# A decoder layer on eight cores: PSUM bank pairs taken in turn in the mixer, all folded products copied by ScalarE, the last pooling blocks a slot sooner, another tile order in the output projection and another ScalarE order ahead of the MLP

## The chip, the cores and the metric

One Trainium2 chip with eight cores. Each core computes one half sequence (2048 tokens) of one of four batch entries, in one launch, with no exchange between cores. The metric is the device time in microseconds of the slowest core.

## The reference, cut to what matters

Each token vector has 2048 channels. The layer is three sub-layers, each `x <- LayerNorm(alpha*x + f(x))`:

```python
# 1. hybrid mixer
proj = x @ w_in                       # 2048 -> pool 1024 | lru 1024 | gate 1024
y_pool = multiscale_pool(u_pool, w_pool, b_pool, pool_scale)   # windows 2/4/8/16
h = rg_lru(causal_depthwise_conv(u_lru, conv_w, conv_b), w_a, b_a, w_x, b_x, lam)  # scan over time
y = concatenate([y_pool, h * gelu(u_gate)]) @ w_out
# 2. cross-attention into 256 memory tokens, 4 heads of 512
q, k, v = x @ w_q, mem @ w_k, mem @ w_v
y = softmax(q k^T / sqrt(512)) v @ w_o
# 3. MLP
y = square(relu(x @ w1)) @ w2         # hidden 8192
```

The queries are never computed. For each head the kernel multiplies `w_q` by `k^T` (a block it calls `m`, so that scores are `x @ m`) and `v` by `w_o` (`vo`). These 2 x 8 products are the "folded products" of the change. They are made during the mixer, copied from PSUM into SBUF as bf16, and stored in DRAM (`m_s`, `v_s`) until attention loads them.

## The kernel before, in words

**Order of the work.** A core makes two passes of 1024 tokens. A pass is mixer, `project_out`, `attention`, `mlp`. Every engine runs its own hand-written program, in order, and the programs meet only in semaphores: `tensor_program`, `scalar_program`, `vector_program`, `gpsimd_program` (which issues the weight loads, f32 in DRAM to bf16 in SBUF) and `sync_program` (which issues stores, the residual rows `xtok` and the LayerNorm parameters).

**The mixer.** `mixer_ops` yields the order that TensorE and ScalarE both follow. Pass 0 has 24 slots: the recurrence needs the state of the first half of the sequence, so the 8 channel blocks are run for two earlier stretches of 1024 tokens and then for the pass's own. Pass 1 has 8. Slot s holds these blocks, each for 1024 tokens:

- `P` (`proj_in`): lru block s, 32 matmuls of 128x512 into two PSUM banks. ScalarE copies it to SBUF (`u_out`), VectorE runs the convolution over it (`conv`: four passes, then a cast into `B`).
- `K` (`kv`), pass 0 only, 32 of them, four for each head, first for `m` then for `vo`. Parts 0 and 1 make keys or values in one bank each, copied by ScalarE (`kt_out`). Parts 2 and 3 are the folded products: four groups in four banks, copied out one bank at a time. `ACT_FOLDS` gives the copies of 27, 30 and 31 to ScalarE (`fold`); the other 13 are made by VectorE (`fold_one`, line 1087), most of them one copy behind each pass of the convolution of the same slot.
- `G` (`gates`): two gate products of lru block s-1, two banks each. ScalarE does two tanh, two exp and a square root over them, with two table loads; VectorE then does two products and the scan (`scan`, line 1072).
- `H` (`gate_in`), 8 a pass: input of the gelu gate, 32 matmuls. `U` (`pool_in`), 8 a pass: input of the pooling, 32 matmuls and in pass 0 a halo product of 16 columns in another bank; VectorE sums it (`sums`). `M` (`pool_map`), 4 a pass, the last one inside `project_out`.

**PSUM.** There are eight banks in four pairs (`PD`). Before a block writes, `take` waits for the last reader of the bank. In the kernel before, the banks are fixed by hand: `P` has banks 0 and 1, `G` has 2, 3 and 4, 5, and a folded product has 6, 7, 4, 5. The second gate product of a slot therefore goes into the banks in which the third and fourth group of the fold just before it lie.

**Weights.** Slabs of 1 MB (in bf16) go through a ring in `RG`: four places in pass 0's mixer, six after it. GpSimd's queue issues the loads in the order `ORDER`, each when the last reader of the slab before it in its place (`BEFORE`) is done. Places 4 and 5 are free after the last `U` of pass 0 (`m_pu.at(0, 7)`), and the first two slabs of `w_out` go there, behind the slab of `K` 31.

**Output projection.** `project_out` makes 32 tiles (cb, t): 4 column blocks by 8 token tiles. The first six of `lagged_order` are begun in six banks with 13 of 16 contraction steps (line 636), then wait for the last pieces of the mixer. Before the first matmul, TensorE waits for four slabs of `w_out`, those of column blocks 0 and 1. VectorE adds each tile to the residual rows, so the first add of each t waits for the load of `xtok`, which SyncE's queue issues after the last store of a folded product and after the last scan. The loads of rows 6 and 7 stand behind the last `pool_map`.

**Before the MLP.** ScalarE casts normalised rows, TensorE transposes them (line 608), ScalarE copies them into `X` (`xT_out`), and the first half of the MLP's first product (line 707) starts when rows 0 to 3 are there. `rstd` is the scale of a row's LayerNorm on ScalarE, and waits for that row's statistics on VectorE.

## Time and profile before

| | us |
|---|---|
| timed runs, median (lowest, highest) | 3444.57 (3118.13, 3554.56) |
| profiled execution | 3117.78 |
| its span on the slowest core | 3116.2 |
| TensorE matmul busy | 2908.6 (93%) |
| VectorE busy | 1105.2 (35%) |
| ScalarE busy | 854.2 (27%) |

The profile is one execution, shown for core 3; the spans of the other cores are 3103.6 to 3116.2 us. Times in rows are microseconds from the start of the span. The mixer of pass 0 takes the first 583 us. "PEclk" is the clock granted to TensorE as a share of full speed; "PEld" is TensorE's weight load, which runs beside the matmuls. In a row of instructions, what stands in brackets is how long the engine was idle before it and who ended that.

### The profile page before, as it was taken

The page shows a single profiled execution, that of the slowest core. Times are in us where ns is not written, and L with a number is a line of the kernel's source. Part 1 is how long each engine was busy: PE and PEld are TensorE (multiplying, and loading weights), DVE is VectorE, ACT ScalarE, POOL GpSimd, SP SyncE. Part 2 cuts the span into 40 slices and gives each one's busy share as a digit, 9 for nine tenths or more (in the row PEclk, how much of TensorE's full clock was granted, in tenths as well). Part 3 has the DMA queues.
Part 4 walks back from the last instruction along what each step waited for, and adds up shares of the span by engine and source line. Part 5 has one row for each costly group of instructions (what it writes and reads, how often), then busy time and mean ns, then how long its engine had stood idle before and what let it go on. Part 6 is the DMA issues. An engine that isn't in the chain of part 4 may idle for free.

```text
span 3116.2 us, 35542 instructions; the slowest of 8 cores (3103.6 to 3116.2 us)
## 1 busy us (share of the span) xinstructions
PE 2908.6 (93%) x14144; PEld 1359.9 (44%) x14144; DVE 1105.2 (35%) x1387; ACT 854.2 (27%) x1054; POOL 177.2 (6%) x268
## 2 busy tenths in 40 slices
PE   5778888699899999999999999999899999999997
PEld 2444444344444444444444444444444444444443
DVE  3765455356730100101103768567401001001025
ACT  3554444315342021021020156043420220210213
POOL 1000000000000000000000000000000000000005
PEclk9888999799999999999999999999999999999998
DMA  9997665852335444343436644622263434433432
GB/s 156 162 152 134 120 112 112 168 169 82 82 70 93 81 83 76 67 86 68 88 75 125 171 83 73 197 82 68 69 108 74 85 59 81 88 75 68 85 65 108
DMA packets 49234, 311.77 MB, mean 100 GB/s; under 512 B 7088, under 2 KB 8368, under 8 KB 13488
## 3 DMA queue, kind: packets, MB, share of 16 engines
q0 software_dynamic: 38112, 254.89, 44.3%
q1 hardware_dynamic: 10960, 54.61, 4.7%
q8 instruction: 116, 1.90, 0.2%
q14 instruction: 46, 0.38, 0.0%
HBM read 522.40 MB, written 25.17 MB: 176 GB/s over the span
## 4 chain that ended last, share of the span: by engine, by line
PE 84%; DVE 6%; issue 3%; DMA 3%; ACT 3%; DVEq 0%; POOLq 0%; POOL 0%; ACTq 0%
PE pd L593 38%; PE pd L707 29%; PE pd L443 13%; DVE A L999 3%; DMA RG<-wall 2%; PE pd L489 1%; ACT A L766 1%; PE pd L636 1%; DMA H<-xpk 1%; DVE A L1072 1%; PE pd L508 1%; PE pd L608 1%; ACT L766 0%; ACT H L766 0%; DVE st L1159 0%
## 5 line engine op out<-in xcount | busy, mean ns | idle before, releaser
L593 PE MATMUL pd<-RG,H 128*128 128x512 bf16 x5440 | 1183.8, 380 | 12.9 <-DVE A L999 12.9
L707 PE MATMUL pd<-X,RG 128*128 128x512 bf16 x4096 | 891.8, 380 | 12.9 <-ACT X L766 12.9
L593 PEld LDWEIGHTS pd<-RG,H 128*128 128x128 bf16 x5440 | 532.5, 98 | 655.9 <-issue 22.1
L707 PEld LDWEIGHTS pd<-X,RG 128*128 128x128 bf16 x4096 | 401.5, 98 | 497.9 <-issue 20.0
L1002 DVE TENSOR_TENSOR A<-A,pd 128x512 f32<-128x512 f32 x192 | 131.8, 686 | 1092.9 <-PE pd L593 1092.9
L766 ACT ACTIVATE pd<-pd 128x1024 f32<-128x1024 f32 (+1 forms) x152 | 132.9, 874 | 1250.9 <-PE pd L707 1250.9
L999 DVE SCALAR_TENSOR_TENSOR A<-A,pd 128x512 f32<-128x512 f32 x192 | 130.8, 681 | 461.7 <-PE pd L593 397.7
L1258 POOL DMA_DIRECT2D RG<-wall x208 | 110.9, 535 | 2635.5 <-PE pd L593 1056.9
L443 PE MATMUL pd<-X,RG 128*128 128x512 bf16 x1024 | 233.1, 389 | 0.0
L443 PE MATMUL pd<-RG 128*128 128x512 bf16 x768 | 180.3, 397 | 2.9 <-DMA RG<-wall 2.9
L766 ACT ACTIVATE H<-pd 128x1024 bf16<-128x1024 f32 (+2 forms) x184 | 167.8, 912 | 38.1 <-PE pd L443 21.0
L443 PEld LDWEIGHTS pd<-X,RG 128*128 128x128 bf16 x1024 | 102.8, 100 | 129.4 <-issue 14.9
L766 ACT ACT_TABLE_LOAD x80 | 102.6, 1283 | 157.1 <-DVE mv L1164 105.4
L1159 DVE BATCH_NORM_STATS2 st<-A 128x6 f32<-128x512 f32 x192 | 133.2, 694 | 20.1 <-DVE A L999 0.9
L999 DVE SCALAR_TENSOR_TENSOR A<-A,ppar 128x1024 f32<-128x1024 f32 x96 | 123.1, 1282 | 8.4 <-DVE A L999 0.5
L443 PEld LDWEIGHTS pd<-RG 128*128 128x128 bf16 x768 | 77.5, 102 | 102.3 <-issue 21.9
L593 PE MATMUL pd<-RG,X 128*128 128x512 bf16 x512 | 114.5, 382 | 0.0
L766 ACT ACTIVATE A<-pd 128x1024 f32<-128x1024 f32 (+1 forms) x56 | 53.7, 959 | 219.7 <-PE pd L443 198.3
L999 DVE SCALAR_TENSOR_TENSOR A<-A,rs,RG 128x2048 f32<-128x2048 f32 x40 | 94.1, 2351 | 42.0 <-ACT rs L766 36.2
L999 DVE SCALAR_TENSOR_TENSOR A<-A 128x1024 f32<-128x1024 f32 x64 | 78.3, 1224 | 68.2 <-ACT A L766 64.5
L443 PE MATMUL pd<-H,RG 128*128 128x512 bf16 x256 | 67.6, 428 | 34.5 <-DMA RG<-wall 24.4
L999 DVE SCALAR_TENSOR_TENSOR A<-A,mv,RG 128x2048 f32<-128x2048 f32 x40 | 94.1, 2352 | 5.1 <-DVE mv L1164 1.4
(90 smaller groups left out, 1359.1 us busy)
## 6 DMA issues: line engine op xcount, KB each, us to landing
RG<-wall POOLq DMA_DIRECT2D x208, 1024.0 KB, 9.7
A<-xtok SPq DMA_DIRECT2D x16, 1024.0 KB, 20.5
RG<-lnp SPq DMA_DIRECT2D x12, 1024.0 KB, 7.0
RG<-m_s POOLq DMA_DIRECT2D x8, 1024.0 KB, 9.2
RG<-v_s POOLq DMA_DIRECT2D x8, 1024.0 KB, 6.1
out_tok<-A SPq DMA_DIRECT2D x8, 1024.0 KB, 3.9
out_tok<-A SPq DMA_DIRECT2D x16, 512.0 KB, 3.1
H<-xpk POOLq DMA_DIRECT2D x4, 1024.0 KB, 25.3
```

Of the source, the lines that this page charges most:

```text
L443: ins = e.matmul(bank(b + tt), lhsT=lhs(k), rhs=rhs(k)[:, tt * 512:(tt + 1) * 512], start=(k == 0), stop=(k == nk - 1))
L489: ins = e.matmul(bank(b)[:, dc * 256:(dc + 1) * 256], lhsT=s[:, k * 256 + dc * 128:k * 256 + dc * 128 + 128], rhs=mem_at(i, k, 0, 256), st ...
L508: ins = e.matmul(bank(b), lhsT=kt_at(i, dc)[:, mh * 128:(mh + 1) * 128], rhs=s[:, dc * 1024 + cc * 512:dc * 1024 + cc * 512 + 512], start= ...
L593: ins = e.matmul(bank(b), lhsT=lhs(n), rhs=rhs, start=(n == 0), stop=(n == nk_each * len(blocks) - 1))
L608: ins = e.transpose(bank_b(b)[:, c * 128:(c + 1) * 128], Bq[h][:, c * 128:(c + 1) * 128], ident[:, :])
L636: ins = e.matmul(bank(BANKS["out", p, cb, t]), lhsT=Hv[:, k, t * 128:(t + 1) * 128], rhs=w[:, (k % 8) * 512:(k % 8) * 512 + 512], start=(s ...
L707: ins = e.matmul(bank(b), lhsT=s[:, k * 256 + o:k * 256 + o + 128], rhs=Xv[:, k, half * 512:(half + 1) * 512], start=(k == 0), stop=(k == ...
L766: return e.activation(out=out, in_=in_, func=func, **kw)
L999: return e.scalar_tensor_tensor(out=out, in0=in0, scalar=scalar, in1=in1, op0=op0, op1=op1)
L1002: return e.tensor_tensor(out=out, in0=in0, in1=in1, op=op)
L1159: e.bn_stats(out=st[:, t, cb * 6:cb * 6 + 6], in_=xft(t)[:, cb * 512:(cb + 1) * 512]).then_inc(*v_st.up("s", li, p, cb, t))
L1258: e.dma_start(out=dst, in_=src).then_inc(*s.up(*key, by=16))
```

## The change

In both mixers the banks are no longer written down with each block: `mixer_ops` hands out the four bank pairs in turn (`pair`). A block of parts 0 and 1 shares a pair, a fold takes two pairs, `G` and `M` take two, the halo product takes the pair that comes next. All copies of folded products are made by ScalarE, behind `u_out` and ahead of the tanh of the same slot; `fold_one` and its calls in `conv` and in VectorE's `mixer` are gone. `U` 7 of pass 0 moves from slot 23 to slot 22, beside `U` 6. `project_out` waits for the two slabs of column block 0 alone, and `lagged_order` makes six tiles of block 0 first. In `mlp`'s ScalarE part the copy `xT_out(1, p, 3)` comes before `rstd(1, p, 4)`, and the scales of rows 5 to 7 come after the activations of c = 1, 3, 5.

```diff
...
-                ("K", f, (6, 7, 4, 5) if f % 4 >= 2 else (6,) if f % 2 == 0 else (7,)) for f in _l]
-         22: [("U", 6, 6), ("M", 1, (2, 4))], 23: [("U", 7, 6), ("M", 2, (2, 4)), ("K", 27, (6, 7, 0, 1))],
+         22: "U6 U7 M1", 23: "M2 K27", 24: "K28 K29 K30 K31"}
-ACT_FOLDS = (27, 30, 31)
...
+    def pair():
+        turn[0] += 1
+        return 2 * ((turn[0] - 1) % 4)
...
+            if kind == "K" and i % 4 < 2:
+                if i % 4 == 0:
+                    shared[i + 1] = pair()
+                    ops.append((kind, i, (shared[i + 1],)))
+                else:
+                    ops.append((kind, i, (shared[i] + 1,)))
+            elif kind == "K":
+                a, b = pair(), pair()
+                ops.append((kind, i, (a, a + 1, b, b + 1)))
+            elif kind in ("G", "M"):
+                ops.append((kind, i, (pair(), pair())))
+            elif kind == "U":
+                b = pair()
+                ops.append((kind, i, (b, 2 * (turn[0] % 4))))
+            else:
+                ops.append((kind, i, (pair(),)))
...
         def lagged_order():
-            return ([(0, 0)] + [x for t in range(1, 8) for x in ((0, t), (1, t - 1))] + [(1, 7)]
-                    + [(2, 0), (2, 1), (2, 2)] + [x for t in range(3, 8) for x in ((3, t - 3), (2, t))]
-                    + [(3, 5), (3, 6), (3, 7)])
+            return ([(0, t) for t in range(6)] + [(1, 0), (1, 1), (0, 6), (1, 2), (0, 7)] + [(1, t) for t in range(3, 8)]
+                    + [(2, 0)] + [x for t in range(1, 8) for x in ((2, t), (3, t - 1))] + [(3, 7)])
...
-                    hold(b, 1, FOLD_SEM[i], i, n)
+                    hold(b, 1, a_fold, i, n)
...
-                for name in (("out", p, 0, 0), ("out", p, 0, 1), ("out", p, 1, 0), ("out", p, 1, 1)):
+                for name in (("out", p, 0, 0), ("out", p, 0, 1)):
                     ring_wait(name)
...
-                    if n == 0:
+                    if n == 0 and i >= 4:
                         e.wait_ge(*d_stg[i % 2].at(i - 4))
...
                         if f[1] % 4 < 2:
                             kt_out(f[1])
-                        elif f[1] in ACT_FOLDS:
+                        else:
                             fold(f[1])
...
+                xT_out(1, p, 3)
                 rstd(1, p, 4)
-                xT_out(1, p, 3)
                 for c in range(12):
                     if c in (2, 4, 7, 9):
                         t = 4 + (2, 4, 7, 9).index(c)
                         cast(1, p, t)
-                        if t < 7:
-                            rstd(1, p, t + 1)
                     relu2(p, 0, c, 0)
+                    if c in (1, 3, 5):
+                        rstd(1, p, 5 + c // 2)
...
-                    stt(xc, sv(OU, ui, 13 + k, T), col(pp, cw + k), xc, ALU.mult, ALU.add).then_inc(*v_conv.up(g, k))
-                    piece()
...
-                e.tensor_copy(out=Bq[g % 2][:, :], in_=xc).then_inc(*v_conv.up("cast", g))
-                piece()
...
-            def fold_one(i, n):
-                e.wait_ge(*m_kv.at(i, n))
-                if n == 0 and i != 2 and i != 3:
-                    e.wait_ge(*d_stg[i % 2].at(i - 4))
-                e.tensor_copy(out=stage_at(i, n), in_=bank(BANKS["kv", i][n])).then_inc(*v_fold.up(i, n))
```

(Of `conv` only the calls of `piece` go; the passes of the convolution stay.)

## Rows read from the trace of the kernel before

**Rows 1.** Stretches: length; busy PE, PEld, DVE, ACT, POOL; PEclk, DMA share, GB/s.

```profile
0.00:122.30 122.30, 79.25 (x342) 36.42 (x342) 65.72 (x84) 50.13 (x48) 13.10 (x27) 0.89 0.99 159
122.30:273.76 151.46, 112.29 (x642) 64.89 (x643) 94.98 (x112) 75.90 (x71) 10.06 (x20) 0.86 0.84 148
273.76:505.72 231.96, 202.36 (x1062) 99.02 (x1062) 113.37 (x143) 99.46 (x95) 12.86 (x24) 0.93 0.68 120
505.72:633.17 127.45, 92.50 (x486) 46.29 (x485) 56.82 (x71) 44.82 (x50) 7.25 (x13) 0.84 0.79 161
```

**Rows 2.** TensorE's waits, 122.30 to 273.76: total us, times, longest.

```profile
PE pd L443 <- DVE A L1087: 39.6, 6, 9.5
```

**Rows 3.** The same, 273.76 to 505.72.

```profile
PE pd L443 <- DVE X L1087: 15.8, 3, 5.3
PE pd L443 <- DVE A L1087: 10.8, 2, 5.6
PE pd L443 <- DMA RG<-wall: 2.9, 1, 2.9
```

**Rows 4.** The same, 505.72 to 633.17.

```profile
PE pd L636 <- DMA RG<-wall: 24.6, 1, 24.6
PE pd L443 <- DVE X L1087: 7.9, 1, 7.9
```

**Rows 5.** TensorE in order of time, slot 9 and the next P: start, us, instruction.

```profile
160.56 7.07 PE L443 MATMUL pd<-X,RG 128*128 128x512 bf16 x32
167.47 3.66 PE L503 MATMUL pd<-A,RG 128*128 128x256 bf16 x32
170.96 0.59 PE L443 MATMUL pd<-B,wa 128*128 128x512 bf16 x2
181.02 1.01 PE L443 MATMUL pd<-B,wx 128*128 128x512 bf16 x2 [9.46 <-DVE A L1087]
181.83 9.02 PE L443 MATMUL pd<-X,RG 128*128 128x512 bf16 x32
```

**Rows 6.** Groups of 0 to 607 us: count | busy us, mean ns | idle before.

```profile
L766 ACT ACT_TABLE_LOAD x56 | 71.8, 1283 | 40.9 <-PE pd L443 35.6 <-DMA ppar<-pp 3.1
L766 ACT ACTIVATE A<-A,dpar 128x1024 f32<-128x1024 f32 x48 | 56.8, 1233 | 0.1
L766 ACT ACTIVATE A<-pd,dpar 128x1024 f32<-128x1024 f32 x48 | 52.0, 1112 | 79.0 <-PE pd L443 78.8
L766 ACT ACTIVATE A<-pd 128x1024 f32<-128x1024 f32 x32 | 32.7, 1021 | 148.0 <-PE pd L443 147.9
L766 ACT ACTIVATE A<-A 128x1024 f32<-128x1024 f32 x24 | 25.4, 1057 | 0.3
L1087 DVE CAST A<-pd 128x512 bf16<-128x512 f32 x32 | 21.9, 685 | 1.3 <-PE pd L503 1.3
...
L766 ACT ACTIVATE X<-pd 128x512 bf16<-128x512 f32 x20 | 11.4, 598 | 25.7 <-PE pd L489 15.9 <-DMA v_s<-X 5.5 <-PE pd L508 4.1
```

**Rows 7.** The chain that ended last, 560 to 640: start, us, what.

```profile
572.58 34.72 DMA RG<-wall
...
607.54 19.39 PE pd L636 x78
```

**Rows 8.** The two loads of w_out issued at 565.3 and 565.8.

```profile
DMA to landing us min/median/max: 20.6/23.5/26.4
```

**Rows 9.** The six loads of xtok issued from 588.3 to 591.6.

```profile
DMA to landing us min/median/max: 34.4/42.2/48.4
```

**Rows 10.** ScalarE and TensorE in order of time, 863 to 870.

```profile
867.25 0.20 ACT L766 ACTIVATE rs<-mv 128x1 f32<-128x1 f32 x1 [11.95 <-DVE mv L1164]
...
867.66 1.92 ACT L766 ACTIVATE X<-pd 128x1024 bf16<-128x1024 bf16 x2
...
869.93 13.13 PE L707 MATMUL pd<-X,RG 128*128 128x512 bf16 x48 [6.39 <-ACT X L766]
```

**Rows 11.** TensorE in order of time, pass 1, slot 8.

```profile
1933.77 1.01 PE L443 MATMUL pd<-B,wa 128*128 128x512 bf16 x2 [3.36 <-ACT H L766]
```

More of the change, by code:

```diff
@@ L60, in mixer_ops @@
     ops = []
+    turn = [0]
+    def pair():
+        turn[0] += 1
+        return 2 * ((turn[0] - 1) % 4)
+    shared = {}
     n = NSTEP[p]
     for s in range(-1, n + 1):
-        if 0 <= s < n:
-            ops.append(("P", G0[p] + s))
-        ops.extend(PRE[p].get(s, []))
-        if 0 <= s - 1 < n:
-            ops.append(("G", G0[p] + s - 1))
-        ops.extend(POST[p].get(s, []))
+        todo = [("P", G0[p] + s)] if 0 <= s < n else []
+        todo += parts(PRE[p].get(s, ""))
+        todo += [("G", G0[p] + s - 1)] if 0 <= s - 1 < n else []
+        todo += parts(POST[p].get(s, ""))
+        for kind, i in todo:
+            if kind == "K" and i % 4 < 2:
[14 more added lines that the diff above has]
+                ops.append((kind, i, (pair(),)))
     return ops
@@ L400, in build_nc @@
                  ("n", 7)]
-        FOLD_SEM = {}
-        for _i in range(32):
-            FOLD_SEM[_i] = a_fold if _i in ACT_FOLDS else v_fold
         def tensor_program(e):
@@ L453, in proj_in @@
                     e.wait_ge(*d_xm.at(0))
-                take2(0)
+                take2(b)
+                BANKS["lru", g] = b
                 src = xsrc(g)
@@ L462, in pre, with gates @@
                         e.wait_ge(*d_x1[k // 4].at("x"))
-                wide(0, lambda k: s[:, k * 256 + o:k * 256 + o + 128], lambda k: src[:, k, :], KC, pre).then_inc(
+                wide(b, lambda k: s[:, k * 256 + o:k * 256 + o + 128], lambda k: src[:, k, :], KC, pre).then_inc(
                     *m_lru.up(g))
-                hold(0, 2, a_u, g)
-            def gates(g):
+                hold(b, 2, a_u, g)
+            def gates(g, banks):
                 e.wait_ge(*v_conv.at("cast", g))
@@ L470, in gates @@
                     e.wait_ge(*d_wg.at("x"))
-                for b, wt, w in ((2, wa, "a"), (4, wx, "x")):
+                for b, wt, w in ((banks[0], wa, "a"), (banks[1], wx, "x")):
                     take2(b)
+                    BANKS["ga", w, g] = b
                     wide(b, lambda k: wt[:, g % 8, :], lambda k: Bq[g % 2][:, :], 1).then_inc(*m_ga.up(w, g))
@@ L873, in mixer @@
                         map_out(p, f[1])
[L874 removed]
+                    if f[:2] == ("H", 0) and p == 1:
                         rstd(2, 0, 7)
@@ L1017, in vector_program, with conv @@
             e.wait_ge(*v_keep.at("u0"))
-            def conv(g, fi):
-                part = iter(range(4))
-                def piece():
-                    if fi is not None:
-                        fold_one(fi, next(part))
+            def conv(g):
                 j, ui, xi = g % 8, g % 2, g % 2
@@ L1133, in mixer @@
                 for s in range(n + 1):
-                    folds = [f[1] for f in PRE[p].get(s, []) if f[1] % 4 >= 2]
-                    later = [f[1] for f in POST[p].get(s, []) if f[0] == "K" and f[1] % 4 >= 2
-                             and f[1] not in ACT_FOLDS]
-                    pools = [f[1] for f in POST[p].get(s - 1, []) if f[0] == "U"]
+                    pools = [i for kind, i in parts(POST[p].get(s - 1, "")) if kind == "U"]
                     if s < n:
-                        conv(G0[p] + s, folds[0] if folds else None)
+                        conv(G0[p] + s)
                     for cc in pools[:1]:
@@ L1145, in mixer @@
                         sums(p, cc)
-                    for i in later:
-                        for k in range(4):
-                            fold_one(i, k)
             def add(key, cb, t, src, first):
```

51 lines of the change are left out of this document (24 added, 27 removed), and 3 rows, old and new, of the table POST0.

## The prediction, written before the changed kernel had run

> **What bounds the kernel now.** The page says that TensorE is busy for 93% of the span, so what can be won is its idle time and the time in which it runs below full clock. Cut into stretches, most of that lies ahead of 633 us [rows 1]: the stretches end where slot 6's gates do (122.30), where `H` 0 begins (273.76), where slot 22's `P` begins (505.72) and where the seventh tile of the output projection begins (633.17). Look at three columns. In the first stretch the DMA share is 0.99: the loads bound it, and nothing in the change loads less. In the second TensorE works for 112 of 151 us, at a clock of 0.86, with the DMA at 0.84. In the third it works for 202 of 232, at 0.93, DMA 0.68. In the fourth, 92.5 of 127.
>
> The queue of waits then names the cause: VectorE's line 1087, the copy of a folded product, ends 39.6 us of TensorE's idle time in the second stretch [rows 2], 15.8 + 10.8 = 26.6 in the third [rows 3] and 7.9 in the fourth, where the wait for `w_out` adds 24.6 [rows 4]. One slot in order of time shows how [rows 5]: the first gate product runs at once, the second stands 9.46 us, because its banks 4 and 5 hold the last two quarters of the fold, and VectorE copies these behind the third pass of the convolution and behind the cast. When it is over, the gate product takes 1.01 instead of 0.59 and the next 32 matmuls 9.02 instead of 7.07: after the idle time TensorE runs for a while at the lower of its two levels, 1.2 instead of 2.4 GHz. So 9.46 us of wait cost 2.4 more, a quarter of the wait.
>
> **Folds and banks, second stretch.** The change takes 13 folds of four copies, 685 ns each, from VectorE, and gives them to ScalarE at 598 ns [rows 6]; in turn the gates get pairs that were last read well before. The six waits of 39.6 go, and with them some 39.6/4 = 10 us of low clock: 50 us are on offer. But DMA was busy for 0.84 of 151.5 = 127 us, and the loads are the same, so no more than 24 can be had; behind VectorE the ring of slabs is late next. It works with four places, so some bubbles stay. I take 20; the ends are 8, if half of the bubbles stay and loads crowd each other, and 24.
>
> Does ScalarE hold? Its work in a slot with one fold: `u_out` 1.02, four copies 2.39, two table loads 2.57, two tanh 2.22, two exp 2.47, a root 1.06 [rows 6] make 11.7 us. TensorE's part of the slot is 7.07 + 3.66 + 1.0 [rows 5], less overlap 11.3. That is level, with a few tenths lost a slot, in a stretch that the loads bound anyway. VectorE, 95 us busy of 151 before [rows 1], loses 24 copies there, some 16 us. The table load decides this cover. In the groups 56 of them take 1283 ns each, and their idle time, 40.9, is all put down to others than themselves [rows 6], so a switch costs 1.28. The Trainium skill, ScalarE: Activation LUTs, What ACT_TABLE_LOAD costs, states against this a further drain of about 1380 ns at each switch, 2.66 in all. By that page ScalarE's slot would be an estimated 14.4 us and it, not TensorE, would set the slots with one fold; the trace doesn't agree, as its 1283 ns stand without such a drain.
>
> **Third stretch.** Five waits, 26.6, and a quarter of that for the clock, 6.6: 33 us. Here most slots also hold `H` and `U`, 7 us of TensorE each, so ScalarE's extra 2.4 is covered, and the DMA floor, 0.68 of 232 = 158, is far. A wait of 2.9 for a slab was there before [rows 3]; slabs are asked for at the same points of TensorE's program, so margins shrink only where a removed wait lay between issue and use. I add 2 us of new waits for slabs: 31. Ends 18 (half of it goes to slabs) and 36.
>
> **Fourth stretch.** Counted from the start of slot 22, in TensorE's full-clock times: `P` 22 6.9, K 24 and 25 7.0, `G` 0.9, `U` 6 and `U` 7 with halo 7.3 each, `M` 1 1.7, `P` 23 6.9, K 26 3.5, `G` 0.9, `M` 2 1.7, K 27 3.5: K 27 is done at 48 or 49, and was at 58.5. Its end issues the slab of K 31 and the first two of `w_out`. The last of these landed 26.4 after its issue [rows 8], so block 0 is there at about 76. Meanwhile TensorE doesn't get through as fast as it could: `G` 23's turn brings the pair of `M` 2. ScalarE reads it only behind the eight pieces of lru block 22: `G` 22 ends at 42.3, two switches, two tanh, two exp and a root are 8.3 [rows 6], two copies of the map some 2.3 (as two tanh, which have their shape), so 53 instead of 48. Behind it stand the fold 2.4, the 8.3 of block 23 and two half-size copies 1.2: 65, and K 30 waits for these. So K 31 ends at 72. ScalarE's last fold uses the stage of K 27, whose store takes some 20 us in that crowd; it ends near 78, and the tiles' banks 0 to 3 wait for it. So the first six tiles begin at about 77; before, at 607.54 - 505.72 = 101.8 [rows 7]. They take 25.6 as before (607.54 to 633.17), until 103. The second block's slabs, issued at 58 and 61, had 34.7 to landing [rows 7] and come by 96, before the seventh tile: that wait is hidden.
>
> Now the residual rows are late next. `xtok` is issued behind that last fold, at 79, and the first row landed 34.4 after its issue, the sixth 48.4 [rows 9]; at this rate VectorE adds the first tile at 113, and TensorE, all six banks full, starts the seventh at 114. The crowd at the DMA engines began some 10 us sooner, though, and the rows are issued 5 later than before against it, so that I take 29 to landing: seventh tile at 109. It was at 127.45, a gain of 19. Rows 1 to 5 follow in steps of about 3, a tile's pace. Rows 6 and 7 are wanted at tiles 9 and 11, not 12 and 14, but land by 136, and with five banks to go TensorE needs none of them before that. Ends: 12 (34.4 in full, a clock loss on top) and 25 (never held by `xtok`).
>
> **The rest.** `U` 7 earlier frees the places of `w_out`, but its slabs stand in GpSimd's order behind K 31's, so by itself it brings nothing; it is what puts K 27 forward. Pass 1 has no folds; the 3.36 us in slot 8 [rows 11] are banks of `M` 2, and by turns the gates get others, where the second waits some 2 for a gelu: 2 us gained, bounds 0 and 4. The tile order starts the normalisation one tile (3.5 us) sooner, with hardly a wait of TensorE behind it: 0, bounds -2 and +3. FF1: the copy of row 3 began at 867.66 behind the scale of row 4, whose statistics came at 867.2 [rows 10]; TensorE's transposes ended 6.39 ahead of 869.93, at 863.5, and the copy takes 1.92. Without the scale ahead it ends at 865.5 and TensorE starts at 865.6 or so, 4.3 sooner. TensorE took 13.13 for the 48 matmuls behind the wait, where 7.07 for 32 makes 10.4; I take half of that loss as gone: 4.3 + 1.4, for two passes 11.4, bounds 8 and 14. The scales of rows 5 to 7 now stand behind activations of c = 1, 3, 5 and cost nothing: each is 0.4 us of ScalarE, hidden by a TensorE group of 3.5; without that cover a cast would be 0.4 later each.
>
> **Sum.** 0 + 20 + 31 + 19 + 2 + 11.4 = 83.4. The profiled execution took 3117.78, 1.6 above its span. 3117.8 - 83.4 = 3034. The median of the three timed runs, 3444.57, stands 10% above the execution that the durations come from, the lowest, 3118.13, agrees with it; the forecast is for an execution like that.
>
> **Rivals.** *The loads take it back.* Every slab is asked for when TensorE leaves another. If the second and third stretch get only their low ends, 8 and 18, and the fourth 14, the sum is 8 + 18 + 14 + 2 + 12 = 54: 3064. For it: 0.84 and 0.99 of DMA, landing times of 20 to 48. Against: a share of 0.68 over the longest stretch.
>
> *ScalarE holds the slots.* If a table switch costs more than its own 1283 ns, at most all the idle time that stands ahead of the 56 loads is its doing, 40.9/56 = 0.73 each [rows 6]. Then the slot is 13.2 against 11.3 on TensorE, 1.9 us for each of the eight folds that no `H` or `U` of the same slot covers (K 2, 3, 6, 7, 10, 11, 26, 27), 15 in all: 3049. Against: in those 40.9 us the rows name TensorE for 35.6. With the drain that the Trainium skill states (ScalarE: Activation LUTs, What ACT_TABLE_LOAD costs) it would be 3.1 for each, an estimated 3059.
>
> *The waits change owner.* The gates no longer wait for VectorE but pairs come back as late from ScalarE, since its copies stand in one order with roots and table loads. Then only `w_out` (15) and FF1 (12) are left: 3091. Against: ScalarE idles 148 us ahead of its 32 copies alone [rows 6].
>
> *Slower.* The fold's four copies now stand between `u_out` and the tanh of the same slot, on the loop tanh, root, scan, convolution, gates. If that loop decides, as it would once ScalarE's slot is longer than TensorE's by more than the idle time it has, each of 16 folds puts its 3.5 us of matmuls and 2.4 of copies into it: 94 us more, less 27 for `w_out` and FF1: 3185. The change then doesn't part the engines but chains them. Against: 148 us of idle again, and that tanh can't start before the fold's matmuls anyway.
>
> **How the numbers follow.** Forecast 0.60, loads 0.19, ScalarE 0.07, owner 0.11, slower 0.03. A difference of 2%, 62 us, is about what a measurement of this kernel can tell from no change, that is below 3055. The forecast's own ends, all on one side, sum to 106 and 44: 3012 and 3074. The range reaches from 3004, since in the third stretch a full clock instead of 0.93 would be 14 us where I count 6.6, to 3078. It holds the forecast and the cases of loads and ScalarE and leaves out "owner" and "slower", 0.14, and a little at either end. Faster by over 2%: 0.57 of the forecast's 0.60, 0.09 of the loads' 0.19, whose price lies near that bound, and 0.06 of ScalarE's 0.07: 0.72. Slower by over 2%: 0.02 of "slower". Within: 0.26.
>
> **What would show it.** In the changed kernel no wait of TensorE names a fold's copy, and the second gate product of slot 9 follows the first within 1 us. `H` 0 begins at about 254, slot 22 at about 455, the first tile's matmuls at 532, the seventh at 563, and a wait for `xtok`, through VectorE's add, stands ahead of it. The second stretch has a DMA share near 0.97. The copy of row 3 begins within 0.3 us of its transpose. I am wrong if ScalarE has no idle time left in the slots with one fold, or if waits for slabs in the third stretch pass 10 us.

## The result, and the profile after

The changed kernel took 3044.18 us as the median of four runs (3043.33 to 3453.73), and the kernel before, run beside it, had a median of 3285.16 (3118.13 to 3554.56). Medians mix in executions in which the cores of a die ran at a lower clock, so the comparison leaves these out: the ratio is 0.975, with a 95% interval of 0.9721 to 0.9779. The profiled execution of the changed kernel took 3044.71 us and its span, on core 3, is 3043.2 against 3116.2: 73.0 us less. All measured gains below are differences of spans, or of places in them, unless a ratio is named.

The stretches of [rows 1], cut at the same points of TensorE's work, with the same columns, and below them the first 4.7 us of the seventh tile:

```profile
122.30:257.98 135.68, 111.64 (x646) 66.37 (x644) 83.83 (x91) 86.73 (x92) 10.54 (x20) 0.91 1.00 166
257.98:456.86 198.88, 192.15 (x1061) 96.98 (x1062) 99.66 (x119) 111.92 (x119) 12.78 (x24) 0.99 0.82 139
456.86:570.36 113.50, 89.48 (x486) 45.66 (x484) 54.53 (x67) 46.79 (x54) 6.88 (x13) 0.92 0.86 156
570.36:737.09 166.73, 161.22 (x864) 77.85 (x865) 101.17 (x143) 57.72 (x120) 6.36 (x12) 0.97 0.41 129
570.30:575.00 4.70, 4.64 (x11) 1.66 (x12) 2.08 (x3) 0.00 (x0) 0.00 (x0) 0.50 1.00 298
```

Against [rows 1] the second stretch is 15.8 us shorter and its DMA share has gone from 0.84 to 1.00; the third is 33.1 shorter, at a granted clock of 0.99 instead of 0.93; the fourth is 13.9 shorter. The stretch after it, which took 162.01 before, is 4.7 longer: something is given back there.

The queue of waits by stretch: from 122.30 to 257.98, then to 456.86, then to 570.4. A row gives the waiting instruction, the releaser, total us, times, longest.

```profile
PE pd L502 <- DMA RG<-wall: 16.6, 3, 6.9
PE pd L516 <- DMA RG<-wall: 3.8, 2, 2.2
PE pd L454 <- DMA RG<-wall: 3.5, 1, 3.5
...
PE pd L454 <- DMA RG<-wall: 6.1, 2, 4.2
...
PE pd L650 <- DMA RG<-wall: 9.6, 1, 9.6
PE pd L607 <- DVE A L1013: 7.3, 1, 7.3
PE pd L454 <- ACT H L780: 3.8, 3, 3.2
PE pd L521 <- ACT X L780: 1.9, 1, 1.9
```

Up to 456.86 the copies of folds end no wait at all; before they ended 39.6 us in the second stretch [rows 2] and 26.6 in the third [rows 3]. In the second, 23.9 us of waits for slabs stand in their place. In the fourth none does either: the 1.9 us (L521) are for ScalarE's copies of the values of K 28 and 29, the 3.8 us mostly for the banks of `M` 2 ahead of the gates of block 23. The wait for `w_out` (L650) has shrunk from 24.6 [rows 4] to 9.6, and a new one of 7.3 names VectorE's add of the residual rows.

Slot 9, TensorE in order of time, where 9.46 us stood before the second gate product [rows 5]:

```profile
158.09 7.07 PE L454 MATMUL pd<-X,RG 128*128 128x512 bf16 x32
164.99 3.66 PE L516 MATMUL pd<-A,RG 128*128 128x256 bf16 x32
168.49 0.59 PE L454 MATMUL pd<-B,wa 128*128 128x512 bf16 x2
168.92 0.59 PE L454 MATMUL pd<-B,wx 128*128 128x512 bf16 x2
```

Nothing stands between the two products, and both take 0.59, at full clock.

The start of the output projection, TensorE in order of time, and below it, from the view of one line, SyncE's six loads of `xtok`, issued from 536.2 to 539.9:

```profile
521.49 7.07 PE L521 MATMUL pd<-RG,X 128*128 128x512 bf16 x32 [1.86 <-ACT X L780]
538.18 6.99 PE L650 MATMUL pd<-RG,H 128*128 128x512 bf16 x24 [9.63 <-DMA RG<-wall]
...
570.36 9.90 PE L607 MATMUL pd<-RG,H 128*128 128x512 bf16 x33 [7.30 <-DVE A L1013]
...
DMA to landing us min/median/max: 33.1/39.8/45.0
```

The first tiles begin at 538.18 (607.54 before), the seventh at 570.36 (633.17 before), held for 7.30 us by the first row of `xtok`. Its matmuls then run at half clock for 4.7 us (the last row of the first block above: PEclk 0.50): 33 of them take 9.90 where 32 take 7.07 at full clock.

FF1 of pass 0, ScalarE's copy of row 3 and TensorE, then the same TensorE row of pass 1; these answer to [rows 10]:

```profile
805.53 1.94 ACT L780 ACTIVATE X<-pd 128x1024 bf16<-128x1024 bf16 x2 [7.89 <-PE pd L622]
...
807.82 10.52 PE L721 MATMUL pd<-X,RG 128*128 128x512 bf16 x48 [1.94 <-ACT X L780]
...
2133.88 10.52 PE L721 MATMUL pd<-X,RG 128*128 128x512 bf16 x48 [1.95 <-ACT X L780]
```

The copy no longer waits behind a scale: TensorE stands 1.94 us, the copy's own length, instead of 6.39, and the 48 matmuls take 10.52 instead of 13.13.

### The profile page after: what moved, and what is told of

Its sections match the earlier page's. It is cut to its first block, busy times and chain, and to the rows that moved or that the text cites. A ratio compares the mean times of both kernels' runs of the same rounds, so it can differ in the third digit from the quotient of the medians.

```text
span 3043.2 us, 35543 instructions; the slowest of 8 cores (3029.6 to 3043.2 us)
## 1 busy us (share of the span) xinstructions
PE 2892.3 (95%) x14144; PEld 1358.1 (45%) x14144; DVE 1075.4 (35%) x1335; ACT 881.6 (29%) x1106; POOL 176.5 (6%) x268
## 3 DMA queue, kind: packets, MB, share of 16 engines
q0 software_dynamic: 38112, 254.89, 47.0%
q1 hardware_dynamic: 10960, 54.61, 5.0%
## 4 chain that ended last, share of the span: by engine, by line
PE 85%; DMA 8%; DVE 3%; issue 2%; ACT 1%; POOL 0%; POOLq 0%; DVEq 0%; ACTq 0%; SPq 0%
PE pd L607 40%; PE pd L721 29%; PE pd L454 13%; DMA RG<-wall 6%; DVE A L1013 2%; DMA A<-xtok 1%; PE pd L502 1%; DMA v_s<-X 1%; PE pd L650 1%; PE pd L521 1%; PE pd L516 1%; PE pd L622 1%; ACT H L780 0%; ACT A L780 0%; ACT X L780 0%
## 5 line engine op out<-in xcount | busy, mean ns | idle before, releaser
L454 PE MATMUL pd<-RG 128*128 128x512 bf16 x768 | 170.3, 382 | 7.4 <-DMA RG<-wall 6.1
L780 ACT ACTIVATE A<-pd 128x1024 f32<-128x1024 f32 (+1 forms) x88 | 71.6, 827 | 243.4 <-PE pd L454 173.6
L780 ACT ACTIVATE X<-pd 128x1024 bf16<-128x1024 bf16 (+1 forms) x104 | 85.0, 858 | 91.0 <-PE pd L622 61.2
## 6 DMA issues: line engine op xcount, KB each, us to landing
RG<-wall POOLq DMA_DIRECT2D x208, 1024.0 KB, 10.5
```

The lines of the kernel that those rows point to most:

```text
L454: ins = e.matmul(bank(b + tt), lhsT=lhs(k), rhs=rhs(k)[:, tt * 512:(tt + 1) * 512], start=(k == 0), stop=(k == nk - 1))
L780: return e.activation(out=out, in_=in_, func=func, **kw)
```

## The experiments

The runs were made in four groups. Those of a group share the chip and the runs of the kernel before; the same changed kernel took 3044.18 on one chip and 3054.2 on another, so across groups only ratios are compared. Gains of a run are worked out from its ratio (0.9953 is 0.0047 of the 3124 of the kernel before, 14.7 us). The first three experiments and `U` 7 in its old slot share a chip with `xtok_first` and the run behind it. `half_k_slabs`, `act_folds_fixed_banks` and `dve_folds_turning_banks` share another, and have one execution each that can be compared; of the changed kernel, run there once more, cores 4 to 7 are read. Diffs are against the changed kernel unless it says otherwise.

**FF1's order alone.** Against the kernel before:

```diff
-                rstd(1, p, 4)
                 xT_out(1, p, 3)
+                rstd(1, p, 4)
 ...
-                        if t < 7:
-                            rstd(1, p, t + 1)
                     relu2(p, 0, c, 0)
+                    if c in (1, 3, 5):
+                        rstd(1, p, 5 + c // 2)
```

> The kernel before with the ScalarE order ahead of the MLP alone (the copy of row 3 before the scale of row 4, the scales of rows 5 to 7 behind c = 1, 3, 5). Theory: the parts add up, since each removes its own wait; between the two traces this part's stretches gave 6.4 us in pass 0 and 7.6 in pass 1, so 14 us here, 3104 us, ratio 0.9955. TensorE's waits at line 707 fall from 12.9 to about 4 us. Rival: what is won there is given back at the next meeting of VectorE and TensorE, so that the span falls by less than 5 us (3113 or more).

Measured: 3109.23, ratio 0.9953 (0.9934 to 0.9973): 14.7 us, as expected (between 8 and 21 by the interval). TensorE's waits of the two passes at this point:

```profile
PE pd L707 <- ACT X L766: 4.0, 2, 2.1
```

It was 12.9 in two waits in the kernel before, so 8.9 of it are wait and the rest, by the 13.1 against 10.5 us for 48 matmuls in the traces of before and after, mostly clock. FF1's part stands by itself and is worth about 14 us, not 11.4.

**The output projection's order alone.** Against the kernel before: the new tile order and the wait for two slabs instead of four.

```diff
         def lagged_order():
-            return ([(0, 0)] + [x for t in range(1, 8) for x in ((0, t), (1, t - 1))] + [(1, 7)]
 ...
+            return ([(0, t) for t in range(6)] + [(1, 0), (1, 1), (0, 6), (1, 2), (0, 7)] + [(1, t) for t in range(3, 8)]
 ...
-                for name in (("out", p, 0, 0), ("out", p, 0, 1), ("out", p, 1, 0), ("out", p, 1, 1)):
+                for name in (("out", p, 0, 0), ("out", p, 0, 1)):
```

> The kernel before with the new tile order and the wait for two slabs of w_out alone. Theory: the first tiles begin when the second slab of block 0 lands, at 592.2 instead of 607.5, and the seventh tile waits for the first residual rows, which landed at 622.7; it starts near 624 instead of 633.2, so 9 us, less 2 to 4 us of low clock behind that wait: 3111 us. Rival: the whole wait for w_out goes (15 us, 3103), if residual rows come as early as TensorE asks for them. Second rival: the tile order costs in pass 1, and the sum is nil.

Measured: 3116.79, ratio 0.998 (0.9969 to 0.999): 6.2 us. The waits show a gain given back at the next load:

```profile
PE pd L635 <- DMA RG<-wall: 9.6, 1, 9.6
PE pd L592 <- DVE A L998: 5.7, 1, 5.7
```

The wait for `w_out` fell from the 24.6 of [rows 4] to 9.6, and the first tiles began at 593.3 instead of 607.5, 14.2 sooner. The seventh tile began only 7.9 sooner, at 625.2, behind 5.7 us for `xtok`, and FF1 only 3.4 sooner. The expectation held: it had the first tiles at 592.2, the seventh near 624, and 5 to 7 us of gain. The residual rows take back half of what the slabs give, and the clock after that wait some more. This is the changed kernel's fourth stretch in small.

**The mixer's part alone** (banks in turn, all folds copied by ScalarE, `U` 7 early), with the old output projection and the old FF1: the two edits above undone in the changed kernel.

> The changed kernel with the old tile order, the old wait for four slabs of w_out and the old ScalarE order ahead of the MLP: banks in turn, all folds on ScalarE and U 7 in slot 22 remain. Theory: H 0 begins at 258 and slot 22 at 457 as in the changed kernel; the first tiles then wait for the fourth slab, which landed at 551.8 there, and the seventh tile starts at 578 instead of 570. Against the kernel before 55 us: 3063 us, ratio 0.982. With out_only and ff1_only the parts then add up to 78, 5 more than the 73 of all together. Rival: without the early start the crowd of loads is less and the fourth slab lands sooner, so that it is within 3 us of the changed kernel plus the 14 of the MLP (3058).

Measured: 3072.68, ratio 0.9836 (0.9814 to 0.9859): 51 us, where 55 and a ratio of 0.982 had been expected, inside the interval. The wait ahead of the first tiles:

```profile
PE pd L651 <- DMA RG<-wall: 24.7, 1, 24.7
```

It is as long as before, so the mixer's gain reaches the output projection undiminished (the seventh tile at 585.3 instead of 633.0, 47.7 sooner) and nothing is added there. The three parts sum to 14.7 + 6.2 + 51.2 = 72.1 us; the whole change is 73.0 on spans, and by its ratios 78 (0.975) and 70 (0.9777, on the chip of these three). They add up within what these intervals can tell, some 10 us; nothing shows that a part needs another.

**`U` 7 in its old slot.**

```diff
-         22: "U6 U7 M1", 23: "M2 K27", 24: "K28 K29 K30 K31"}
+         22: "U6 M1", 23: "U7 M2 K27", 24: "K28 K29 K30 K31"}
```

> The changed kernel with U 7 back in slot 23, between the gates of slot 23 and M 2. Theory: U 7's 7.3 us then stand ahead of M 2 and K 27, so K 27 ends some 7 us later after the start of slot 22 (57 instead of 49.8), the two slabs of w_out are issued 7 us later and the first tiles begin later by about as much: 3051 us, 7 us above the changed kernel. Rival: the loads of w_out and the residual rows are held by the DMA engines' crowd and not by their issue, and ScalarE's delay ahead of G 23 (3.2 us) vanishes, so that it is no more than 2 us above (3046 or less).

Measured: 3052.52, ratio 0.9769 (0.9747 to 0.9791). The changed kernel has 0.975 (0.9721 to 0.9779) and, on the chip of this run, 0.9777 (0.9756 to 0.9798). The intervals lie over each other, and the 7 us of the theory are not there: what the earlier `U` 7 is worth can't be told from nothing. The traces say the same. TensorE waits 12.4 for `w_out` instead of 9.6, but 5.0 instead of 7.3 for `xtok`, and the 3.8 us of the gates of block 23 are gone; from slot 22's `P` to the seventh tile it is 109.5 to 112.1 us on the eight cores here, and 109.9 to 114.5 in the changed kernel on this chip.

**Half of the slabs of K 2 to K 15 loaded.** This kernel leaves half of these slabs' bytes out; everything else runs as in the changed kernel.

```diff
+                if name[0] == "kv" and 2 <= name[1] < 16:
+                    load(slot(SLOT[name])[:, 0:2048], source(name)[:, 0:2048], d_ring[SLOT[name]], name)
+                else:
+                    load(slot(SLOT[name]), source(name), d_ring[SLOT[name]], name)
```

> The changed kernel with only the first half of each slab of K 2 to 15 loaded; the other half of these products is left out of what the output needs (old contents are multiplied, as many matmuls as before). Theory: in the changed kernel the second stretch (122.3 to H 0) is bound by the loads, DMA share 1.00; with 11 of its 19 loads halved, TensorE's own work decides, 101 us at full clock, so that H 0 begins at 225 to 235 instead of 258 and the waits of K's groups for slabs (16.6 + 9.3 us) fall below 5. Rival: ScalarE's 11.7 us a slot decides the pace; then slots with one fold stay at 12 us or more and H 0 begins at 245 or later whatever is loaded.

Measured: 3008.9, span 3007.4, and `H` 0 begins at 225.23. TensorE's only waits between 122 and 225, then the `P` of two slots that follow each other, then that stretch's busy times with the columns of [rows 1]:

```profile
PE pd L502 <- DMA RG<-wall: 4.1, 2, 3.0
```
```profile
145.87 7.07 PE L454 MATMUL pd<-X,RG 128*128 128x512 bf16 x32
...
157.14 7.07 PE L454 MATMUL pd<-X,RG 128*128 128x512 bf16 x32
...
122.00:225.00 103.00, 98.88 (x624) 61.62 (x623) 80.03 (x87) 81.59 (x87) 8.98 (x17) 0.98 1.00 163
```

With fewer bytes the second stretch is 33 us shorter and TensorE is busy for 98.88 of 103 us at 0.98 clock. The slots with one fold are 157.14 - 145.87 = 11.27 us apart, which is TensorE's own length, with all folds on ScalarE. So in the changed kernel the loads bind the second stretch, and ScalarE doesn't. But it is close: 81.59 of 103 over the stretch, and in the slot with one fold ScalarE stands idle for under 0.2 us apart from the gaps between its instructions (its rows are shown further down). The DMA share is 1.00 in this kernel too, at 163 GB/s, while TensorE hardly waits, so a full share by itself doesn't tell what binds; that the stretch shrinks with the bytes does.

**Which half of the mixer's edit does it?** Two kernels, both with the new output projection and the new FF1: all folds copied by ScalarE, but the banks fixed as before and `U` 7 in its old slot; and the copies left with VectorE, but the banks in turn. In short, against the kernel before and against the changed kernel:

```diff
-ACT_FOLDS = (27, 30, 31)
+ACT_FOLDS = tuple(i for i in range(32) if i % 4 >= 2)
```

> All folds on ScalarE, but banks written down by hand as before (P in 0 and 1, gates in 2 to 5, folds in 6, 7, 4, 5) and U 7 in slot 23; tile order, slabs of w_out and MLP as in the changed kernel. It tells the copier from the banks. Theory: the wait of 9.5 us came from VectorE's convolution between the copies; on ScalarE the four copies follow TensorE's groups at 0.6 us each, so that the second gate product waits under 1 us even in the shared banks, and slot 22 begins near 457 as in the changed kernel. P in one pair alone waits for u_out, which stands behind the root, some 1 us in slots with one fold. Span 3052 with the 7 of U 7. Rival: it is the turning banks that free the gates; then waits of 3 us or more stay in each of the 12 slots, and slot 22 begins at 480 or later.

```diff
+ACT_FOLDS = (27, 30, 31)
 ...
+        FOLD_SEM = {_i: (a_fold if _i in ACT_FOLDS else v_fold) for _i in range(32)}
```

> The changed kernel with 13 folds copied by VectorE again, between the passes of the convolution, the banks in turn. Theory: the wait moves: with a fold in banks a, b, c, d the second gate product takes P's pair and is free, but the next P takes the fold's first pair and the next K its second, which VectorE leaves 7 us later, while TensorE is 7 us further; so the waits fall from 74 to below 15 us and most of the gain is there without ScalarE, slot 22 begins at 457 to 465. Rival: VectorE's chain (root, scan, convolution with its folds, cast, gates) is then the bound, 13.5 us a slot against 11.3, and slot 22 begins at 475 or later.

Measured, one execution each: spans of 3052.9 and 3062.8. First the waits of the one and its slot 9, then the waits of the other and its slots 9 and 10:

```profile
PE pd L442 <- ACT A L765: 3.2, 8, 0.4
PE pd L442 <- ACT X L765: 1.6, 4, 0.4
...
170.94 0.59 PE L442 MATMUL pd<-B,wx 128*128 128x512 bf16 x2 [0.41 <-ACT A L765]
```
```profile
PE pd L456 <- DVE A L1102: 23.6, 7, 6.1
...
PE pd L456 <- DVE X L1102: 7.4, 4, 2.0
...
PE pd L557 <- DVE X L1102: 3.6, 1, 3.6
...
176.07 9.24 PE L456 MATMUL pd<-X,RG 128*128 128x512 bf16 x32 [5.98 <-DVE A L1102]
```

With ScalarE as the copier, the fixed banks cost 0.41 us in each slot with a fold, 4.8 in all: its copies stand right behind the fold's matmuls and are done when the gates want the banks. With VectorE as the copier, turning the banks moves the wait: the gates go through and the next `P` stands 5.98 us, and its matmuls take 9.24 for 7.07. The three lines above keep 34.6 us of 74.1 (39.6, 15.8, 10.8 and 7.9 in [rows 2 to 4]), where under 15 had been expected. Each edit alone takes away more than half of the wait, and the change of the copier takes nearly all of it.

The landmarks say the same more sharply. As means over cores 4 to 7 of this chip, slot 22 begins at 457.7 in the changed kernel, at 460.4 with the banks fixed and at 471.1 with VectorE as the copier (475.2 on the core shown, the sign of the expectation's rival), and the spans are 3042, 3044 and 3057. So once ScalarE copies, the banks in turn and the earlier `U` 7 together bring some 2 us, which one execution each can't tell from nothing; nearly all of the mixer's gain is the copier's.

**The residual rows first.** If `xtok` binds the seventh tile, issuing it sooner should pay. In this run SyncE issues rows 0 to 5 behind the scan of step 23 and ahead of the last stores, and GpSimd holds the third block of `w_out` back until row 1 is there:

```diff
+                if name == ("out", 0, 2, 0):
+                    e.wait_ge(*d_xt[1].at(0))
 ...
+                if i == 30:
+                    e.wait_ge(*v_y.at(23))
+                    for t in range(6):
+                        if t == 5:
+                            e.wait_ge(*v_mix.at(0, 7))
+                        e.dma_start(out=xft(t), in_=xtok[t * 128:(t + 1) * 128, :]).then_inc(*d_xt[t].up(0, by=16))
```

> The changed kernel, but SyncE issues rows 0 to 5 of xtok in pass 0 right behind the scan of step 23 and ahead of the stores of folds 30 and 31, and GpSimd holds the two slabs of w_out's third block (0,2) until xtok's row 1 has landed. In the changed kernel xtok was issued at 536.23, landed 33.1 us later, TensorE waited 7.30 us for it ahead of the seventh tile and then ran at a granted clock of 0.50 for 4.7 us. Theory (xtok's landing holds the seventh tile, and with it some 5 us of low clock): rows issued at about 531 and ahead of the third block's two slabs land at 551 to 556, no wait of TensorE names VectorE's add of xtok, the time falls by 7 to 12 us: 3032 to 3037. Rival (the bytes in the crowd are the same, what is put first makes another late): another wait, for w_out's second or third block or a stage store, takes its place, the time within 3 us of the changed kernel's, 3041 to 3047.

The next has the slabs of `w_out`'s first block ahead of K 30's slab in the ring's order too:

```diff
+        for _o in (("out", 0, 0, 0), ("out", 0, 0, 1)):
+            ORDER.remove(_o)
+            ORDER.insert(ORDER.index(("kv", 30)), _o)
```

> As the run before, and the two slabs of w_out's block 0 also stand ahead of fold 30's slab in the order in which the ring is filled. Theory (the first tiles wait for w_out alone, 9.6 us in the changed kernel): the slabs are issued some 8 us sooner, the heads begin at about 530 instead of 538.2, the seventh tile at 555 to 558, the time 3024 to 3030. Rival: the slabs of K 30 and K 31 come later by as much, TensorE waits for these ahead of the heads instead, and the heads begin at 536 to 540 as before: no faster than the run before.

And the changed kernel beside them:

> The changed kernel once more, beside the two runs above on the same chip: 3041 to 3047, ratio to the kernel before 0.972 to 0.978, the seventh tile at 569 to 572, with the wait of 7 us for xtok ahead of it.

Measured: 3062.03, ratio 0.9802 (0.9785 to 0.982); 3063.83, ratio 0.9809 (0.9792 to 0.9827); and the changed kernel 3054.2, ratio 0.9777 (0.9756 to 0.9798). Its wait for `xtok` in the output projection is a single one of 6.5 us, and the seventh tile began at 578.65, some 8 us later than expected, as slot 22 did (466.2, and 456.9 in the first trace). Here are the first run's loads of `xtok` and its wait for row 6, then the second run's waits for the slab of K 30 and for `xtok`:

```profile
DMA to landing us min/median/max: 15.5/28.6/46.8
...
613.93 32.93 PE L607 MATMUL pd<-RG,H 128*128 128x512 bf16 x144 [11.98 <-DVE A L1013]
```
```profile
536.01 5.59 PE L525 MATMUL pd<-RG,X 128*128 128x512 bf16 x16 [11.39 <-DMA RG<-wall]
...
615.04 32.96 PE L611 MATMUL pd<-RG,H 128*128 128x512 bf16 x144 [16.39 <-DVE A L1017]
```

The first row of `xtok` now lands 15.5 us after its issue and the seventh tile begins at 567.35, 11.3 sooner, 9.5 of it counted from slot 22: so far the theory is right. Then 16.8 us are lost at the fifth, sixth and seventh rows (0.43, 4.38 and 11.98), and the time is 7.8 us longer. Row 6 was issued 4.6 us sooner than in the changed kernel beside it (565.6 for 570.2) and landed at 612.9 instead of 602.7. With `w_out` first as well, K 30's slab is late by 11.39 instead, and nothing is won. In both the rival held, at a worse price than its own: what is put first makes another late.

**The residual rows first, nothing held back.** As the first of these, but without GpSimd's wait, and with the normalisation's parameters (`lnp`) behind rows 6 and 7:

```diff
                         e.wait_ge(*m_pool.at(p, 7))
-                        load_gb(0, p)
+                load_gb(0, p)
```

> The changed kernel, with rows 0 to 5 of xtok in pass 0 issued right behind the scan of step 23, as in xtok_first, but no slab of w_out held back for them, and with the two slabs of normalisation parameters (lnp) issued behind rows 6 and 7 instead of ahead of them, in both passes. In xtok_first the first row landed 15.5 us after its issue and the seventh tile began 11 us sooner than in the unchanged kernel beside it, but rows 6 and 7, behind lnp and the slabs held back, landed at 613 and 615 and TensorE waited 12.0 us for row 6, 16.8 in all. Theory A (that late wait came from what I held back and from lnp ahead of rows 6 and 7): row 6 lands by 600, TensorE's waits for xtok are under 6 us in all, the ratio to the kernel before is 0.972 to 0.976 where the unchanged kernel had 0.9777. Theory B (the stretch from the first tile on is bound by bytes, whichever go first: the kernel before had a DMA share of 1.01 there and so has every version): w_out's blocks 1 to 3 or row 6 are late instead, waits of 8 us or more stay, the ratio is 0.976 to 0.982.

Measured: 3050.75, ratio 0.9762 (0.9747 to 0.9777). TensorE's waits there, 456 to 740, and the stretch 550 to 600 in the columns of [rows 1]:

```profile
PE pd L650 <- DMA RG<-wall: 6.5, 1, 6.5
PE pd L607 <- DVE A L1013: 4.3, 3, 2.9
```
```profile
550.00:600.00 50.00, 45.36 (x208) 19.77 (x207) 13.41 (x20) 2.41 (x2) 1.05 (x2) 1.00 1.01 247
```

Row 6 lands at 594, the waits for `xtok` are 4.3 us in three pieces, and the clock doesn't fall behind them (PEclk 1.00 from 550 to 600), as theory A wanted. So the late wait of `xtok_first` was made by what was held back, or by `lnp` ahead of row 6; this run changes both and doesn't part them. But the ratio lies at the end of theory A's range and at the beginning of theory B's, and its interval takes in the changed kernel's 0.975 and 0.9777. This kernel can't be called faster than the changed one. No kernel of the study can, other than the one that leaves bytes out.

## Why the prediction was right or wrong

**The number.** 3034 was forecast and 3044.18 came, inside the range of 3004 to 3078. That it would be faster by over 2% was given 0.72, and it was. Two things were wrong all the same. One is what the 3034 was set against. The paragraph *Sum* took the profiled execution's 3117.8, saw that the median of the runs shown, 3444.57, stood 10% above it, and left the two side by side. Read against that median, which is the time given for the kernel before, 3034 is a gain of 12%, where the measured one is 2.5%; only 83.4/3117.8 = 2.7% was forecast for the change. The step that fails there is that the term for the excess of the median was left out: 3444.57 is the middle one of three times, two of which lay far above the third, and 326 us of it are not this kernel's work (a further execution of it took 3125.76). The other is the sum of the terms: 83.4 was forecast and 73.0 found, with the second and the fourth stretch too high and a cost behind the fourth that was put at nothing.

| step | forecast (ends) | measured |
|---|---|---|
| first stretch | 0 | 0 |
| second | 20 (8 to 24) | 15.8 |
| third | 31 (18 to 36) | 33.1 |
| fourth | 19 (12 to 25) | 13.9 |
| tile order, up to attention's second part | 0 (-2 to 3) | -4.7 |
| FF1, two passes | 11.4 (8 to 14) | 6.4 + 7.6 |
| mixer of pass 1 | 2 (0 to 4) | 0.8 |

**Second stretch: the term was mis-sized by 4.2.** The mechanism was as forecast: the copies' waits are gone, waits for slabs come in (23.9 of the 39.6 us), the DMA share is at its stop. The step that failed is the floor of "0.84 of 151.5 = 127". A share of busy time isn't a fixed amount of work. The casting queue's part of it, before and then after, over the second stretch:

```profile
q0 software_dynamic: 2632, 19.19, 78.7%
```
```profile
q0 software_dynamic: 2641, 19.27, 93.1%
```

19.19 MB took 0.787 x 151.46 = 119 us before, 19.27 MB took 0.931 x 135.68 = 126 after: the same bytes cost 7 us more once nothing lets the queue run empty. Another estimate stood in [rows 1]: bytes over the rate of a stretch that is already full. 148 GB/s for 151.46 us, at the first stretch's 159/0.99 = 161, is 139.6, a gain of 12. It is no floor either, as the rate became 166: 135.68 came, 8.7 above the one and 3.9 below the other. And the clock gave nearly nothing there: TensorE's busy time went from 112.29 to 111.64, as waits for slabs bring the clock down as waits for copies did (behind the one of 6.92 us, at 202.16, 32 matmuls of 128x256 take 6.02 us instead of some 3.65).

**Third stretch: right, and 2 low.** Waits went from 29.5 to 6.7, so 22.8 of it are waits. The rest, 10.2, is busy time (202.36 to 192.15): the clock gave 10, where a quarter of 26.6 had been counted. Slabs cost 3.2 us more there, against 2 forecast.

**Fourth stretch: two landing times.** The working up to K 31 held within 1 us, with the wait of the gates of block 23 for `M` 2's banks, which it named: the end of K 31 was forecast 72 us behind the start of slot 22 and came at 71.7, and `xtok` was issued at 79.4 for 79. Then `w_out`'s second slab, taken at 26.4 to landing [rows 8], took 30.3, so the heads began at 81.3 instead of 77. That was hidden. What counted was `xtok`: [rows 9] had 34.4 for the first row, and 29 was taken, since "the crowd began some 10 us sooner". It took 33.1, and the seventh tile came at 113.5 for 109. The row was nearly right and the argument away from it was wrong: five slabs of `w_out` and two stores were in flight when the rows were issued, and the stores stood ahead of them in SyncE's own queue. Issued ahead of these stores, the first row landed after 15.5 us in `xtok_first` and after 14.4 in `all_xtok_first`, where no slab was held back; so the place behind the stores makes most of its 33. That holds for the first row alone: the median of the six is 39.8 behind the stores and 36.8 ahead of them. The wait that was forecast to come next did come, as named, through VectorE's add.

**Behind it: a cost that wasn't counted.** The tile order was costed at 0. The 4.7 us lost there are mostly not the order's, but the clock behind the new 7.3 us wait: 33 matmuls in 9.90 instead of some 7.3 are 2.6 of them, and another block at low clock at 701 (8.76 for 7.07) is 1.7, behind a wait of 2.25 that was there before too. The 8.76 is there in `mixer_only` too, with the old order and no wait for `xtok`, so it needs neither of them; why that wait cost clock only now stays open. The prediction priced the clock wherever a wait went and, beyond the bounds, nowhere where one came. `all_xtok_first` shows the other side: with waits of 2.9 us at most, the clock stays at 1.00 from 550 to 600.

**FF1: right in its mechanism, 2.6 low.** The waits fell by 4.45 and 4.52 (4.3 forecast). The 48 matmuls fell from 13.13 to 10.52, all of what was lost to the clock, where half had been taken. `ff1_only` gives 14.7 by itself.

**Pass 1's mixer: 0.8 for 2.** The wait of 3.36 [rows 11] became 1.84, for the gelu as forecast, and 0.50, for the copy of `M` 2, and the matmuls behind it still run slow.

**The rivals.** *ScalarE holds the slots* is out: the slots with one fold are 11.27 us apart in `half_k_slabs`. ScalarE in slot 9 of the changed kernel, in order of time, shows what a table switch costs:

```profile
158.10 1.28 ACT L780 ACT_TABLE_LOAD   x1
159.40 2.12 ACT L780 ACTIVATE A<-pd,dpar 128x1024 f32<-128x1024 f32 x2
161.41 2.36 ACT L780 ACTIVATE A<-A,dpar 128x1024 f32<-128x1024 f32 x2
163.84 1.28 ACT L780 ACT_TABLE_LOAD   x1
165.14 1.06 ACT L780 ACTIVATE A<-A 128x1024 f32<-128x1024 f32 x1
166.10 2.47 ACT L780 ACTIVATE A<-pd 128x1024 f32<-128x1024 f32 x4
168.75 0.60 ACT L780 ACTIVATE A<-pd 128x512 bf16<-128x512 f32 x1 [0.18 <-PE pd L516]
169.36 1.28 ACT L780 ACT_TABLE_LOAD   x1
```

The second load begins 0.07 us behind the end of the exp before it, and the tanh and the root begin 0.02 us behind theirs: 1.28 us in all, twice. The Trainium skill, ScalarE: Activation LUTs, What ACT_TABLE_LOAD costs, has a further drain of about 1380 ns at each switch; the trace doesn't agree, and the trace decides. From load to load the slot is 11.26 us, where TensorE's is 11.27, and ScalarE is idle for 0.18 us of it beside the gaps of under 0.1 between instructions. The prediction's "level" was right, its 11.7 some 0.6 too much, and its sign of being wrong, that no idle time is left there, nearly came true: with a little more work ScalarE would set these slots. *The loads take it back* is what happened in the second stretch and at `xtok`, at a third of its price: 10 us instead of 30, as the third stretch held with its share of 0.82. *The waits change owner* holds for 3.8 us alone, the gates of block 23, and was inside the forecast; with the banks alone (`dve_folds_turning_banks`) the waits change the one who waits, not the one they wait for. *Slower* had nothing for it.

Of the markers, these held: no wait names a fold's copy, the second gate product follows at once, slot 22 came at 456.9 for 455, the second stretch's share was 1.00 for 0.97, `xtok` holds the seventh tile, the waits for slabs in the third stretch are 6.1 (under 10), and the copy of row 3 follows its transposes at once. These were off: `H` 0 at 258.0 for 254, the first tile at 538.2 for 532, the seventh at 570.4 for 563.

## What to carry to other kernels

When a copy moves to an engine that does it right behind its producer, the wait goes, and the first thing to ask is what the DMA engines were doing during it. The busy share of a stretch with pauses gives too low a floor (here by 8.7 us of 135.7); bytes over the rate of a stretch that is already full came nearer (3.9 too high), and the truth lay between. A landing time in a crowd is best taken from the nearest row as it stands, and a load put first makes the one behind it late. Price a new wait as wait plus low clock, exactly as a removed one. When a change has two halves, run each alone: here the banks in turn added next to nothing to the new copier.

## What the runs showed of the hardware that was not expected

The DMA busy share rises with the crowd for the same bytes (above: 119 us against 126 for 19.2 MB). And the two queues get very different rates out of it. First the whole span of the changed kernel, then the second queue in the second stretch (packets, MB, share of 16 engines' span):

```profile
q0 software_dynamic: 38112, 254.89, 47.0%
q1 hardware_dynamic: 10960, 54.61, 5.0%
```
```profile
q1 hardware_dynamic: 864, 3.15, 6.1%
```

The first carries the weights, which are read as f32 and written as bf16, and a few slabs of `m_s` and `v_s`, which are bf16 already: 254.89 MB in 0.470 x 3043.2 = 1430 us, 178 MB written in a millisecond of full share, and about twice that, 356, read. The second carries the plain copies: 54.61 MB in 152 us, 359. By bytes read the two means agree, so a slab of 1 MB costs the DMA engines about what 2 MB of `xtok` do. In the second stretch alone the same working gives 153 written (19.27 MB in 126 us), some 305 read, and 381 for the second queue, so the agreement is one of means. The Trainium skill, DMA: Bandwidth & Descriptors, Specifications, has a limit of about 358 GB/s of HBM for a core; the two means lie at it, and the stretch on both sides of it, so no run here shows it as a limit.

The place in its own queue can decide the landing of what stands first: the first row of `xtok` (1 MB) took 33.1 us to land behind two stores of 0.5 MB on SyncE's queue, and 14.4 ahead of them, with as many slabs in flight on GpSimd's queue (five). The two stores then landed 47 us after their issue instead of 22 to 25, and the sixth row landed no sooner (45.9 us for 45.0).
